# Two narrow gate products: high and low activations in one pass of 512 columns

**Profiler page.** The page is one execution under the profiler, slowest core; times in us unless marked ns, Lnnn a source line. Parts: engine busy times, 40 slices in busy tenths (PEclk is TensorE's granted clock), DMA queues, the critical chain, the costliest instruction groups (busy, mean ns, idle before and its releaser), DMA issues.

```text
span 1191.0 us, 18057 instructions
## 1 busy us (share of the span) xinstructions
PE 1173.6 (99%) x6856; PEld 1014.9 (85%) x6856; DVE 765.2 (64%) x1079; ACT 597.9 (50%) x875; POOL 143.4 (12%) x174
## 2 busy tenths in 40 slices
PE   7999999999999999999999999999999999999998
PEld 6999988888888887898878888888899978888886
DVE  6677545486876545565445677764678887777652
ACT  5765564445445344543434544444577656544441
POOL 1000000050122001211100112110100101121100
PEclk9999999999999999999999999999999999999999
DMA  8655334543555654645435455556445225555540
GB/s 330 232 195 195 108 141 177 196 156 142 212 181 209 228 189 155 229 150 192 161 135 215 157 188 198 178 198 222 148 147 212 72 91 207 213 196 176 176 177 36
DMA packets 32420, 212.01 MB, mean 178 GB/s; under 512 B 4233, under 2 KB 4893, under 8 KB 8168
## 3 DMA queue, kind: packets, MB, share of 16 engines
q1 hardware_dynamic: 29384, 201.68, 46.9%
q0 software_dynamic: 2688, 9.26, 2.2%
q10 hardware_dynamic: 288, 0.23, 0.1%
HBM read 210.08 MB, written 1.08 MB: 177 GB/s over the span
## 4 chain that ended last, share of the span: by engine, by line
PE 95%; DVE 2%; ACT 1%; issue 1%; POOL 0%; DMA 0%; SPq 0%; DVEq 0%; POOLq 0%; ACTq 0%
PE acc L459 48%; PE acc L607 17%; PE aux L459 10%; PE acc L609 9%; PE acc L530 1%; PE acc L532 1%; PE acc L534 1%; PE acc L488 1%; PE aux L2712 1%; PE aux L2773 1%; PE aux L699 1%; PE aux L2315 1%; PE aux L2743 1%; PE aux L2334 1%; DMA gains<-in_gains 0%
## 5 line engine op out<-in xcount | busy, mean ns | idle before, releaser
L432 ACT ACTIVATE wh<-raw 128x2048 fp32r<-128x2048 f32 x189 | 360.8, 1914 | 171.1 <-PE acc L459 127.1
L440 DVE TENSOR_TENSOR wl<-raw,wh 128x2048 fp32r<-128x2048 f32 x126 | 288.0, 2293 | 233.7 <-ACT wh L432 226.8
L607 PE MATMUL acc<-hx,wh 128*128 128x512 f32 x864 | 305.4, 399 | 0.0
L609 PE MATMUL acc<-hx,wl 128*128 128x256 f32 x864 | 242.7, 281 | 0.0
L459 PE MATMUL acc<-wh,hx 128*128 128x512 f32 x672 | 215.3, 395 | 0.0
L607 PEld LDWEIGHTS acc<-hx,wh 128*128 128x128 f32 x864 | 162.3, 188 | 40.5
L609 PEld LDWEIGHTS acc<-hx,wl 128*128 128x128 f32 x864 | 163.2, 189 | 0.1
L447 DVE TENSOR_TENSOR wl<-raw,wh 128x1024 fp32r<-128x1024 f32 x127 | 159.5, 1256 | 3.6 <-ACT wh L432 3.2
L459 PEld LDWEIGHTS acc<-wh,hx 128*128 128x128 f32 x672 | 126.0, 188 | 27.3 <-issue 1.1
L459 PE MATMUL acc<-wl,hx 128*128 128x512 f32 x336 | 130.9, 390 | 0.0
L459 PE MATMUL acc<-hx,wh 128*128 128x256 f32 x704 | 128.9, 285 | 0.0
(11 more groups left out here) (382 smaller groups left out, 1804.9 us busy)
## 6 DMA issues: line engine op xcount, KB each, us to landing
raw<-in_stream SPq DMA_DIRECT2D x189, 1024.0 KB, 4.8
bias_b<-in_bias POOLq DMA_DIRECT2D x6, 512.0 KB, 6.2
grow<-in_grows POOLq DMA_DIRECT2D x4, 512.0 KB, 4.0
nbias<-strip POOLq DMA_DIRECT2D x4, 512.0 KB, 4.9
x<-in_x SPq DMA_DIRECT2D x2, 512.0 KB, 4.0
raw<-in_stream SPq DMA_DIRECT2D x2, 512.0 KB, 6.0
y<-x SPq DMA_DIRECT2D x4, 256.0 KB, 2.0
s<-cums POOLq DMA_DIRECT2D x1, 512.0 KB, 3.8
```

Source lines behind the costliest of these rows:

```text
L432: nc.scalar.activation(wh[:, s, :], raw[:, s, :], ACT.Copy).then_inc(hi_ready, 1)
L440: nc.vector.tensor_tensor(wl[:, s, :], raw[:, s, :], wh[:, s, :].bitcast(F32), ALU.subtract).then_inc(lo_ready, 1)
L607: nc.tensor.matmul(out[:, :], wh[:, s, cols], hx[:, k].rearrange("p a n -> p (a n)"), start=(k == 0), stop=False, skip_group_check=True)
L609: last = nc.tensor.matmul(out[:, 0:SEQ], wl[:, s, cols], hh[:, k, :], start=False, stop=(k == KT - 1), skip_group_check=True)
```

**Old kernel.**

| what | before |
|---|---|
| time, median of 3 runs | 1193.2 us (1193.12 to 1193.62) |
| the profiled execution: its time | 1192.81 us |
| the profiled execution: its span | 1191.0 us |
| TensorE matmul busy (PE) | 1173.6 us, 99% of the span |
| TensorE weight load busy (PEld) | 1014.9 us, 85% |
| VectorE busy (DVE) | 765.2 us, 64% |
| ScalarE busy (ACT) | 597.9 us, 50% |
| the chain that ended last | PE 95%, DVE 2%, ACT 1%, issue 1% |
| mean granted TensorE clock | 0.999 of full speed |

**Computes.**

```python
# first block: forgetting attention
proj = h @ w_in                       # f_logit is 4 of its columns
log_f = jax.nn.log_sigmoid(f_logit + b_forget)
cum = jnp.cumsum(log_f, axis=1)
s = q @ k * HEAD_DIM ** -0.5 + cum[q] - cum[k]
...
# second block: sparse attention (NSA)
proj = x @ w_in
q = proj[..., :H * d]
gate = jax.nn.sigmoid(proj[..., H * d:]).reshape(B, S, G, R, 3)
# gate weighs the compressed, selected and window outputs of each head
```

**Patch.**

`few_rows` gets weights with the high and the low columns side by side in one tile and runs one matmul of 512 columns for each k tile, over high and low activations together. The bank then holds four partial products: weights high or low (by partition) times activations high or low (by column). Three of them are added on VectorE; the fourth, low x low, is not used. The weights are padded so that the low rows start at partition 32 (forgetting gate, whose 4 high columns are repeated 8 times) or 64 (second gate, 48 columns padded to 64). Adding the second gate's parts stands on VectorE ahead of the first selected scores and writes `gate_z`, which the sigmoid reads. The forgetting gate's addition moves behind the second batch's scores. On TensorE the two transposes of the second gate move behind the first half of the product q1.

```diff
-        wfh, wfl = sb("wfh", [P, KT, 4], F32R), sb("wfl", [P, KT, 4], F32R)
+        wf2, = arena_after(16 * 1024, ("wf2", [P, KT, 36], F32R))
...
-        w_gate, wgh, wgl = arena_after(after_small, ("w_gate", [P, KT, 48], F32), ("wgh", [P, KT, 48], F32R),
-                                       ("wgl", [P, KT, 48], F32R))
-        gate_f, = arena_after(after_kv, ("gate_f", [48, SEQ], F32))
+        w_gate, wg2 = arena_after(after_small, ("w_gate", [P, KT, 64], F32), ("wg2", [P, KT, 128], F32R))
+        gate_f, gate_z = arena_after(after_kv, ("gate_f", [48, SEQ], F32), ("gate_z", [48, SEQ], F32))
...
-            act.wait_ge(ng_mm, 1)
+            act.wait_ge(ng_sum, 1)
             a.activation(gate_f[:].rearrange("p (t n) -> p t n", t=2),
-                         aux[0:48, 4, 0:SEQ].rearrange("p (t n) -> p t n", t=2)[:, :, ::-1], ACT.Sigmoid).then_inc(ng_out, 1)
+                         gate_z[:].rearrange("p (t n) -> p t n", t=2)[:, :, ::-1], ACT.Sigmoid).then_inc(ng_out, 1)
...
-            v.tensor_copy(wfh[:], w_f[:]).then_inc(wf_ready, 1)
+            v.tensor_copy(wf2[:, :, 0:32].rearrange("p k (a n) -> p k a n", n=4),
+                          w_f[:].rearrange("p k (a n) -> p k a n", a=1).broadcast_to([P, KT, 8, 4])).then_inc(wf_ready, 1)
             dve.wait_ge(wf_ready, 1)
-            v.tensor_tensor(wfl[:], w_f[:], wfh[:].bitcast(F32), ALU.subtract).then_inc(wf_ready, 1)
+            v.tensor_tensor(wf2[:, :, 32:36], w_f[:], wf2[:, :, 0:4].bitcast(F32), ALU.subtract).then_inc(wf_ready, 1)
 
             def forget_z():
 
                 dve.wait_ge(f_done, 1)
-                v.tensor_scalar(fz[:, 0], aux[0:4, 4, 0:SEQ], b_f[:, 0:1], -1.0, ALU.add, ALU.mult).then_inc(f_in, 1)
+                chain(v.tensor_copy(fz[:, 1], aux[32:36, 4, 0:SEQ]))
+                chain(v.scalar_tensor_tensor(fz[:, 1], aux[0:4, 4, SEQ:2 * SEQ], b_f[:, 0:1], fz[:, 1], ALU.add, ALU.add))
+                v.scalar_tensor_tensor(fz[:, 0], aux[0:4, 4, 0:SEQ], -1.0, fz[:, 1], ALU.mult, ALU.subtract).then_inc(f_in, 1)
...
                 if p == 1:
-                    forget_z()
                     sticks_between()
...
                 if p == 1:
                     scores_in(p)
+                    forget_z()
...
             k_take(0)
             k_take(1)
             stage_lo(3)
+            dve.wait_ge(ng_mm, 1)
+            chain(v.tensor_copy(gate_z[:], aux[64:112, 4, 0:SEQ]))
+            chain(v.tensor_tensor(gate_z[:], gate_z[:], aux[0:48, 4, SEQ:2 * SEQ], ALU.add))
+            v.tensor_tensor(gate_z[:], gate_z[:], aux[0:48, 4, 0:SEQ], ALU.add).then_inc(ng_sum, 1)
             scores_take("s0")
...
-            def few_rows(h, l, n, bank):
-
-                out = aux[0:n, bank, 0:SEQ]
+            def few_rows(w, n, bank):
+
                 for k in range(KT):
-                    mm(out, h[:, k, :], hh[:, k, :], start=(k == 0))
-                    mm(out, h[:, k, :], hl[:, k, :])
-                    last = mm(out, l[:, k, :], hh[:, k, :], stop=(k == KT - 1))
+                    last = mm(aux[0:n, bank, :], w[:, k, 0:n], hx[:, k].rearrange("p a n -> p (a n)"), start=(k == 0),
+                              stop=(k == KT - 1))
                 return last
...
-                    few_rows(wfh, wfl, 4, 4).then_inc(f_done, 1)
+                    few_rows(wf2, 36, 4).then_inc(f_done, 1)
...
-            few_rows(wgh, wgl, 48, 4).then_inc(ng_mm, 1)
+            few_rows(wg2, 112, 4).then_inc(ng_mm, 1)
             scores_of("s0")
+            nsa_q("q1", 0)
             pe.wait_ge(ng_out, 1)
             for t in range(TT):
                 tr = nc.tensor.transpose(aux[:, 4, t * 48:(t + 1) * 48], gate_f[:, t * P:(t + 1) * P], ident[0:48, 0:48])
             tr.then_inc(ng_mm, 1)
-            nsa_q("q1", 0, 1)
+            nsa_q("q1", 1)
```

More of the change, by code:

```diff
@@ L324, in build @@
         sub_done, ft_ready = sem("sub_done"), sem("ft_ready")
+        ng_sum = sem("ng_sum")
         mix_tail, mix_turned, mix_done = sem("mix_tail"), sem("mix_turned"), sem("mix_done")
@@ L2184, in _ @@
             dve.wait_ge(nsa_const, 16 * 2)
-            v.tensor_copy(wgh[:], w_gate[:]).then_inc(wg_ready, 1)
+            v.tensor_copy(wg2[:, :, 0:64], w_gate[:]).then_inc(wg_ready, 1)
             dve.wait_ge(wg_ready, 1)
-            v.tensor_tensor(wgl[:], w_gate[:], wgh[:].bitcast(F32), ALU.subtract).then_inc(wg_ready, 1)
+            v.tensor_tensor(wg2[:, :, 64:128], w_gate[:], wg2[:, :, 0:64].bitcast(F32), ALU.subtract).then_inc(wg_ready, 1)
             k_take(0)
@@ L3008, in lay_out @@
                            a["mix_norm_post_2"][1], a["ffn_norm_post_2"][1]]),
-        "w_f": narrow(w[:, ff:ff + 4]), "w_gate": narrow(nsa[:, [D + 3 * h + b for b in (1, 2, 0) for h in heads]]),
+        "w_f": narrow(w[:, ff:ff + 4]),
+        "w_gate": narrow(nsa[:, [D + 3 * h + b for b in (1, 2, 0) for h in heads] + [D] * 16]),
         "w2k": a["cmp_w2_k_2"].reshape(2, P, HD).transpose(1, 0, 2),
```

**Estimate beforehand.** The prediction took TensorE's stream to set the time: two products losing some 0.95 us each, together 1.9 us, with no new TensorE wait, gave 1193.2 - 1.9 = 1191.3 us. The range was 1190.5 to 1192.3 us.

**Effect.** The edit hardly moved the run time (-0.15%).

| what | before | after |
|---|---|---|
| time, median of 20 runs each | 1193.32 us (1192.72 to 1195.04) | 1191.64 us (1191.07 to 1192.7) |
| the profiled execution: its span | 1191.0 us | 1189.7 us |
| PE busy | 1173.6 us | 1172.5 us |
| PE matmuls recorded | 6856 | 6824 |
| DVE busy | 765.2 us | 768.0 us |

The ratio is 0.9985, 95% interval 0.9979 to 0.9992: 1.68 us less, a small gain that the interval keeps clear of 1.

A forecast was written before the change was run, and what follows sets the result against it.

The forecast's parts named there:

- That TensorE's stream sets the time, so that a product's loss reaches the end: At both narrow products: TensorE, 95% of the chain of waits, sets the time; what leaves its stream should leave the end.
- The size, 0.95 us for each product: Each gate's product: 24 matmuls become 8 of about 0.22 or 0.23 us, about 1.8 us, losing some 0.95 us.
- That fewer weight columns might bring up to 2.1 us: In both products, 36 and 112 weight columns might raise the total gain from 1.9 to up to 2.1 us.
- That the moved transposes cost nothing: Second gate's transposes behind half of q1: TensorE should not wait for them; the sum held no cost for the move.
- That the transposes, placed behind half of q1, find the sigmoid done: Second gate: additions end with the scores, the sigmoid starts roughly as before, so TensorE should not wait at the transposes.
- That VectorE's three operations fit into its idle time: Per gate about 1.4 us: second gate's within 4.11 us idle; forgetting gate's delay a split about 1 us, absorbed by 3.97.
- The slower end: VectorE's extra 1.4 us before the first selected scores makes TensorE wait later; about 1194.5 us; slower by over 0.2%: 0.06.

**Why the prediction was right, and where its terms were off.**

The kernel became 1.68 us faster, from 1193.32 to 1191.64 us (ratio 0.9985, 0.9979 to 0.9992). The main cause is that TensorE, which makes up 95% of the chain that ended last, issues 8 matmuls of 512 columns instead of 24 of 256 in each of two narrow products: 2.76 became 1.85 us and 2.75 became 1.83 us, 1.83 us together. Splitting the following product q1 around two transposes took back 0.19 us (5.94 us unbroken, 3.07 + 3.06 us in halves). That leaves 1.64 us by these terms; the profiles show 1.75 us from the first narrow product to the end.

- **That TensorE's stream sets the time, so that a product's loss reaches the end.** Right. With the second gate changed alone the kernel took 1192.56 us, with the forgetting gate changed alone 1192.2 us, against 1193.33 us; from the first narrow product to the end of the span the two profiles are 0.79 and 0.94 us shorter, together 1.73 us of the whole change's 1.75 us. The 838 us between the products did not change.
- **The size, 0.95 us for each product.** Nearly: 0.91 and 0.92 us. The forecast of 0.22 to 0.23 us a matmul held, since 1.85 / 8 = 0.231 and 1.83 / 8 = 0.229 us. The granted clock was 1.00 of full speed around both products, which is the 2.4 GHz level. The Trainium skill's "TensorE: Matmul & The Clock Gate", section "Back-to-back issue gap", gives columns / 2.4 GHz + 2.5 ns as the gap of isolated matmuls, about 216 ns for 512 columns and 109 ns for 256; an estimate by that formula, though the matmuls here run in a stream with a weight load each, is 24 x 109 - 8 x 216 ns = 0.89 us a product. The trace agrees with this difference (0.91 and 0.92 us), while each gap in it is 5 to 15 ns longer.
- **That fewer weight columns might bring up to 2.1 us.** Wrong: 512-column matmuls start 0.23 us apart with 36 or 112 weight columns, as with the full 128.
- **That the moved transposes cost nothing.** This step failed: the forecast let TensorE not wait for them, which held, but left out that they now cut q1 in two, which cost 0.19 us: 0.09 us lost on TensorE ahead of them and 0.10 us behind them. With the old products and the moves alone (the transposes behind half of q1, the forgetting gate's operation behind the second batch's scores) the kernel took 1193.31 us against 1193.33 us, q1 took the same 3.07 + 3.06 us, and the profile from the first narrow product on was 0.15 us longer than before. The forecast's 1.9 us was too much mostly by this term, and for the rest because each product lost a few hundredths less.
- **That the transposes, placed behind half of q1, find the sigmoid done.** Right, and needed: with the transposes directly behind the scores the kernel took 1192.44 us, and TensorE waited 0.88 us for the sigmoid. The forecast let the sigmoid start roughly as before because the three additions end with the scores. It did, 3.75 us after the start of its product where before had 3.76 us, but the additions did not set it: they had ended at 875.23 us, and the sigmoid began at 875.79 us, behind a weight split of 1.91 us and a table load of 1.28 us on ScalarE.
- **That VectorE's three operations fit into its idle time.** Right. Ahead of the first selected scores they took 0.43 + 0.41 + 0.41 us, ended at 875.23 us, and VectorE still waited 0.22 us for the scores where it had waited 4.11 us. In the first block they pushed the next weight split by 1.34 us (54.06 to 55.40 us), somewhat more than the 1 us forecast; the idle time ahead of the split after it shrank from 3.97 to 2.56 us.
- **The slower end**, VectorE's extra work reaching TensorE later in the stage, did not come: TensorE's waits of 1.1, 1.0 and 0.4 us for VectorE between 900 and 1000 us are the same before and after.

The timing of each part alone has an interval that reaches 1; what carries the division between the parts are the durations of TensorE's rows, which repeat to 0.01 us in every profile. Of the 0.1 us between the sum of the rows and the profiles a part is rounding, as the spans are given to 0.1 us: counted to VectorE's last operation, which started at 1187.15 us before and 1185.89 us after, the gain is 1.71 us. The other 0.07 us have no row of their own and stay open.

**What to carry to other kernels.**

Where TensorE's stream is the chain, a narrow product with a split operand can be run over both parts as one wide moving operand: the number of matmul columns falls from three passes to two, at the price of one partial product that is not used and of a few small additions on an engine with idle time. Shortening one product uncovers the next thing that hid behind it, here a sigmoid with its table load, so a consumer's place in the order has to move along. When it moves, cutting a product in two is not free; a place where the stream already changes from large to small matmuls may be cheaper, but no kernel here tried one behind the first half of q1.

**What the runs showed of the hardware.**

- The cut of one product by two small transposes cost 0.19 us beyond the transposes' own 0.25 us, in three kernels alike (3.07 + 3.06 us against 5.94 or 5.95 us in the three with q1 unbroken). It is lost at the two changes between large and small matmuls, 0.09 us into the transposes and 0.10 us out of them. The kernel before has the same two delays elsewhere: from the second gate's product into the scores (0.21 us from 875.01 to 875.22 us, where that product steps by 0.115 us) and out of the transposes (0.34 us for the first two matmuls of q1, from 876.97 to 877.31 us). What in the engine causes them was not tested.
- Matmuls of 256 columns followed each other by 0.12 us with 128 weight columns and by 2.75 / 24 = 0.115 us with 48, those of 512 columns by 0.23 us with 128, 112 and 36 alike. That the weight columns are the cause of the small difference at 256 was not tested.
- A VectorE operation on 4 rows of 256 took about as long as one on 48 rows: 0.41 us for the copy on 4 rows, 0.43 us on 48.
- The time until the first narrow product scattered from 32.00 to 32.59 us over the six profiles, more than half of what one of the two products gained, so spans of single profiles had to be compared from that product on.
